# Chunked attention with high/low operands stacked into two matmuls, transposes three steps behind their scores

**Profile.** One profiled execution on the slowest core, in us unless ns is written; L12 is line 12 of the kernel. 1 busy time (PEld: TensorE's weight loads), 2 busy tenths in 40 slices (PEclk: granted clock), 3 DMA queues, 4 the chain that ended last, 5 costly groups with the idle time before them and its releaser, 6 DMA issues.

```text
span 2794.2 us, 34049 instructions
## 1 busy us (share of the span) xinstructions
PE 2703.3 (97%) x12660; PEld 2222.7 (80%) x12660; DVE 1222.6 (44%) x1998; ACT 594.8 (21%) x1091; POOL 797.2 (29%) x450
## 2 busy tenths in 40 slices
PE   6999999989999999999899999999989999999997
PEld 5878888867888888888688888888768888888885
DVE  8225555575222223224745544445573333322225
ACT  3112112122000000001344443344530000000002
POOL 3223333243333333332201111111123333333335
PEclk9999999999999999999999999999999999999998
DMA  3223221111111111111100010011011111111101
GB/s 135 100 88 106 72 69 55 56 53 46 53 45 45 45 45 45 53 53 46 40 25 33 30 39 24 32 39 39 23 38 46 53 53 45 45 46 57 48 30 60
DMA packets 53220, 143.50 MB, mean 51 GB/s; under 512 B 5392, under 2 KB 15776, under 8 KB 53168
## 3 DMA queue, kind: packets, MB, share of 16 engines
q1 hardware_dynamic: 35632, 119.71, 12.4%
q10 hardware_dynamic: 17536, 23.07, 2.4%
HBM read 130.13 MB, written 12.63 MB: 51 GB/s over the span
## 4 chain that ended last, share of the span: by engine, by line
PE 46%; DVE 3%; issue 1%; ACT 1%; POOL 0%; DMA 0%; DVEq 0%; ACTq 0%; POOLq 0%; SPq 0%
PE bank L434 11%; PE bank L435 10%; PE bank L436 10%; PE scores L434 3%; PE scores L435 2%; PE scores L436 2%; PE probs_t L597 2%; PE probs_t L436 1%; PE probs_t L434 1%; PE probs_t L435 1%; DVE full L933 0%; DVE rstd L923 0%; PE bank L648 0%; DVE acc L915 0%; DVE prob L1157 0%
## 5 line engine op out<-in xcount | busy, mean ns | idle before, releaser
L434 PE MATMUL bank<-hn_hi,w_hi 128*128 128x512 f32 x2048 | 813.8, 397 | 23.6 <-DVE hn_lo L938 19.3
L436 PE MATMUL bank<-hn_hi,w_lo 128*128 128x512 f32 x2048 | 802.1, 392 | 0.0
L435 PE MATMUL bank<-hn_lo,w_hi 128*128 128x512 f32 x2048 | 801.1, 391 | 0.0
L352 POOL TENSOR_SCALAR w_hi<-raw 128x1024 fp32r<-128x1024 f32 x212 | 247.2, 1166 | 1933.1 <-PE bank L436 1359.0
L354 POOL TENSOR_TENSOR w_lo<-raw,w_hi 128x1024 fp32r<-128x1024 f32 x212 | 517.7, 2442 | 17.7
L434 PEld LDWEIGHTS bank<-hn_hi,w_hi 128*128 128x128 f32 x2048 | 386.6, 189 | 116.0 <-issue 15.4
L436 PEld LDWEIGHTS bank<-hn_hi,w_lo 128*128 128x128 f32 x2048 | 386.6, 189 | 82.3
L435 PEld LDWEIGHTS bank<-hn_lo,w_hi 128*128 128x128 f32 x2048 | 387.0, 189 | 78.0 <-issue 1.2
L1008 DVE TENSOR_TENSOR full<-bank,atmp 128x512 f32<-128x512 f32 x88 | 60.9, 691 | 715.7 <-ACT atmp L810 714.1
L810 ACT ACTIVATE atmp<-bank 128x512 f32<-128x512 f32 x88 | 52.6, 598 | 1152.5 <-PE bank L436 1152.5
L1017 DVE TENSOR_TENSOR x<-probs_t,x 128x512 f32<-128x512 f32 x240 | 162.7, 687 | 110.5 <-PE probs_t L436 110.3
(11 more groups left out here) (141 smaller groups left out, 3737.0 us busy)
## 6 DMA issues: line engine op xcount, KB each, us to landing
raw<-w_units_in SPq DMA_DIRECT2D x212, 512.0 KB, 3.2
v_raw<-v_scratch ACTq DMA_DIRECT2D x16, 512.0 KB, 4.1
bias<-rel_scratch ACTq DMA_DIRECT2D x8, 640.0 KB, 3.8
x<-x_t_in SPq DMA_DIRECT2D x16, 256.0 KB, 6.5
v_scratch<-atmp ACTq DMA_DIRECT2D x16, 256.0 KB, 2.5
v_scratch<-full ACTq DMA_DIRECT2D x16, 256.0 KB, 2.6
out_t<-x SPq DMA_DIRECT2D x16, 256.0 KB, 2.0
ws_raw<-w_s_t_in ACTq DMA_DIRECT2D x8, 64.0 KB, 1.8
```

Of the source, the lines that this page charges most:

```text
L352: pool.tensor_scalar(w_hi[slot][:, :], raw[r][:, :], 1.0, 1.0, ALU.mult, ALU.mult).then_inc(w_split, 1)
L434: pe.matmul(out, lh, rh, start=start, stop=False)
L435: pe.matmul(out, lh, rl, start=False, stop=False)
L436: last = pe.matmul(out, ll, rh, start=False, stop=stop)
```

**Starting point.**

| what | before |
|---|---|
| time, median of 3 runs | 2794.89 us (2792.25 to 2797.68) |
| time of the profiled execution | 2796.26 us |
| span of the profiled execution | 2794.2 us |
| TensorE (PE) busy | 2703.3 us, 97% |
| VectorE (DVE) busy | 1222.6 us, 44% |
| ScalarE (ACT) busy | 594.8 us, 21% |
| mean granted clock of TensorE | 0.987 |
| the eight pairs of the attention, from the start of the span | about 1385 to 2030 us |
| scores in the attention | 224 products of three matmuls |
| probabilities times values in the attention | 288 products of three matmuls |

**Reference program.**

```python
def chunk_attention(h, w_qkv, rel_bias, w_out):
    """Each CHUNK of queries attends to its own chunk and LEFT_CHUNKS previous chunks."""
    ...
    def one_chunk(c):
        ...
        s = jnp.einsum('bqhd,bkhd->bhqk', qc, kc).astype(jnp.float32) * scale + bias
        valid = kj >= pad - start
        s = jnp.where(valid[None, None], s, -jnp.inf)
        p = jax.nn.softmax(s, axis=-1).astype(vc.dtype)
        return jnp.einsum('bhqk,bkhd->bqhd', p, vc)
    ...
    return o @ w_out
```

**Modification.**

- Scores: the query tile holds, over its 128 partitions, the 64 rows of the high part and the 64 rows of the low part of one head (q2). One matmul multiplies it by the key's high part twice over (k2_hi), one by the key's low part over zeros (k2_lo). That is two matmuls over 128 rows for three over 64.
- Values: the weights hold a head's high part in 64 columns and its low part in the other 64 (v2). One matmul takes pt_hi, one pt_lo, for three. The two halves of the result lie on different partitions: ScalarE moves one half of it to the other partitions (o_move, two instructions at each of the steps 7, 11, 15 and 19), and VectorE adds them (o_add, two instructions), before o_hi and o_lo are made from the sum.
- The query's high and low parts take two instructions for one, the key's high part four for one, the key's low part two for one.
- There are three probability buffers for two, and the transposes of a step come three steps behind its scores (LAG) and stand behind the scores in TensorE's order; a pair takes 20 steps.
- In ScalarE's order within a step, pt_hi stood first and stands behind the exponential now; in VectorE's, pt_lo stood ahead of the bias and row maximum and stands behind them, ahead of the output additions.

The core of the diff:

```diff
-        q_hi = sb("q_hi", [P, SEQ], F32R)
-        q_lo = sb("q_lo", [P, SEQ], F32R)
-        k_hi = sb("k_hi", [P, SEQ], F32R)
-        k_lo = sb("k_lo", [P, SEQ], F32R)
-        vz_hi = sb("vz_hi", [P, BLOCKS, 2, P], F32R)
-        vz_lo = sb("vz_lo", [P, BLOCKS, 2, P], F32R)
+        q2 = sb("q2", [P, 2, SEQ], F32R)
+        k2_hi = sb("k2_hi", [P, 2, SEQ], F32R)
+        k2_lo = sb("k2_lo", [P, 2, SEQ], F32R)
+        v2 = sb("v2", [P, BLOCKS, 2, P], F32R)
         bias = sb("bias", [P, 2, WIN])
-        prob = [sb(f"prob{i}", [P, WIN]) for i in range(2)]
+        prob = [sb(f"prob{i}", [P, WIN]) for i in range(3)]
         pt_hi += [sb("pt_hi1", [P, 2 * WIN // P, P], F32R)]
         pt_lo += [sb("pt_lo1", [P, 2 * WIN // P, P], F32R)]
+        o_side = sb("o_side", [P, 2 * P])
+        o_full = sb("o_full", [P, HALF])
...
-        OUT0 = {11: (0,), 12: (1,), 13: (2,), 14: (3,), 15: (4,), 16: (5,), 17: (6,), 18: (7,)}
-        NEXT_Q = [{8: (0,), 9: (1, 2), 11: (3, 4), 13: (5, 6), 14: (7,)}, {16: (0,), 17: (1, 2, 3), 18: (4, 5)}]
+        OUT0 = {12: (0,), 13: (1,), 14: (2,), 15: (3,), 16: (4,), 17: (5,), 18: (6,), 19: (7,)}
+        NEXT_Q = [{8: (0,), 9: (1, 2), 11: (3, 4), 13: (5, 6), 14: (7,)}, {16: (0,), 17: (1, 2), 18: (3, 4), 19: (5,)}]
+        LAG = 3
+        STEPS = 16 + LAG + 1
...
-                    product(scores[:, SHIFT + at:SHIFT + to], (q_hi[rows, tq], q_lo[rows, tq]), (k_hi[rows, tk], k_lo[rows, tk]),
-                            True, True, qk_done if to == WIN else None)
+                    out = scores[:, SHIFT + at:SHIFT + to]
+                    pe.matmul(out, q2[:, head, tq], k2_hi[:, head, tk], start=True, stop=False)
+                    mm = pe.matmul(out, q2[:, head, tq], k2_lo[:, head, tk], start=False, stop=True)
+                mm.then_inc(qk_done, 1)
...
-                if c % 4 == 0:
-                    ge(pe, o_lo_done, it * 2 + i // 4)
+                if c % 2 == 0:
+                    ge(pe, o_added, it * 8 + c)
...
-                    product(out, (vz_hi[:, key, head, :], vz_lo[:, key, head, :]), parts,
-                            head == 0 and key == both[0][0] and n == 2, head == 1 and q == 1,
-                            pv_done if q == 1 else None)
+                    pe.matmul(out, v2[:, key, head, :], parts[0], start=head == 0 and key == both[0][0] and n == 2, stop=False)
+                    mm = pe.matmul(out, v2[:, key, head, :], parts[1], start=False, stop=head == 1 and q == 1)
+                    if q == 1:
+                        mm.then_inc(pv_done, 1)
...
-                for m in range(19):
-                    if 0 <= m - 2 < 16:
-                        transpose_probs(it, m - 2)
+                for m in range(STEPS):
                     if m < 16:
                         scores_of(it, m)
+                    if 0 <= m - LAG < 16:
+                        transpose_probs(it, m - LAG)
                     for k in V_1.get(m, ()):
                         part(it, "v", 1, k, u + 2, 2)
                     if m in (1, 3):
...
                     for h in range(NH2 if not last else 0):
                         for k in NEXT_Q[h].get(m, ()):
                             part(it, "q", h, k, u + 3, 3)
-                    if m >= 4 and m % 2 == 0:
-                        values(it, m // 2 - 2)
+                    if m >= 5 and m % 2 == 1:
+                        values(it, (m - 5) // 2)
...
-                    p_hi_part(it, name, h, flipped(q_hi[:, toks(h)]), tiled(p_bank(it, name, h)[:, :]), HD ** -0.5)
+                    act.wait_ge(p_done, p_number(it, name, h) + 1)
+                    for head in range(2):
+                        op = act.activation(flipped(q2[rows_of(head), head, toks(h)]),
+                                            tiled(p_bank(it, name, h)[rows_of(head), :]), ACT.Copy, scale=HD ** -0.5)
+                    op.then_inc(p_hi, 1)
+
+                def key_hi(h):
+                    act.wait_ge(p_done, p_number(it, "k", h) + 1)
+                    for to in range(2):
+                        for head in range(2):
+                            op = act.activation(k2_hi[rows_of(head if to == 0 else 1 - head), head, toks(h)],
+                                                p_bank(it, "k", h)[rows_of(head), :], ACT.Copy)
+                    op.then_inc(p_hi, 1)
+
+                def o_move(tiles):
+
+                    act.wait_ge(pv_done, it * 8 + (2 * tiles + 2))
+                    ge(act, o_added, it * 8 + 2 * tiles)
+                    for head in range(2):
+                        act.activation(o_side[rows_of(head), :], bank[3][rows_of(1 - head), head * 2 * P:(head + 1) * 2 * P],
+                                       ACT.Copy).then_inc(o_moved, 1)
 
                 if first:
                     load_bias(0)
                     query_hi(-1, 0)
-                    p_hi_part(it, "k", 0, k_hi[:, toks(0)])
+                    key_hi(0)
                     hi_tiles(2, 1)
                     query_hi(0, 1, "q first")
                 else:
-                    p_hi_part(it, "k", 0, k_hi[:, toks(0)])
-                p_hi_part(it, "k", 1, k_hi[:, toks(1)])
-                for m in range(19):
-                    if 0 <= m - 2 < 16:
-                        s = m - 2
+                    key_hi(0)
+                key_hi(1)
+                for m in range(STEPS):
+                    if 0 <= m - 1 < 16:
+                        s = m - 1
+                        c = slice(s % 3, s % 3 + 1)
+                        act.wait_ge(inv_done, it * 16 + (s + 1))
+                        act.activation(prob[s % 3][:, window(s):], prob[s % 3][:, window(s):], ACT.Copy,
+                                       scale=rowinv[:, c]).then_inc(normed, 1)
+                    if m < 16:
+                        off = window(m)
+                        c = slice(m % 3, m % 3 + 1)
+                        act.wait_ge(neg_done, it * 16 + (m + 1))
+                        act.activation(prob[m % 3][:, off:], prob[m % 3][:, off:], ACT.Exp, bias=negmax[:, c],
+                                       accum_out=rowsum[:, c]).then_inc(exp_done, 1)
+                    if 0 <= m - LAG < 16:
+                        s = m - LAG
                         act.wait_ge(t_done, it * 16 + (s + 1))
                         ge(act, pv_done, it * 8 + (s // 2 - 1))
                         act.activation(pt_tiles(pt_hi, s), tiled(probs_t[:, window(s):WIN]), ACT.Copy
                                        ).then_inc(pt_hi_done, 1)
-                    if 0 <= m - 1 < 16:
-                        s = m - 1
-                        act.wait_ge(inv_done, it * 16 + (s + 1))
-                        act.activation(prob[s % 2][:, window(s):], prob[s % 2][:, window(s):], ACT.Copy,
-                                       scale=rowinv[:, s % 2:s % 2 + 1]).then_inc(normed, 1)
-                    if m < 16:
-                        off = window(m)
-                        act.wait_ge(neg_done, it * 16 + (m + 1))
-                        act.activation(prob[m % 2][:, off:], prob[m % 2][:, off:], ACT.Exp,
-                                       bias=negmax[:, m % 2:m % 2 + 1],
-                                       accum_out=rowsum[:, m % 2:m % 2 + 1]).then_inc(exp_done, 1)
                     if m in (1, 3):
-                        p_hi_part(it, "vt", m // 2, in_heads(vz_hi, m // 2), by_head(p_bank(it, "vt", m // 2)))
+                        p_hi_part(it, "vt", m // 2, v2_part(m // 2, False), by_head(p_bank(it, "vt", m // 2)))
                     if m == 15 and not last:
                         load_bias(it + 1)
-                    if m in (10, 18):
-                        act.wait_ge(pv_done, it * 8 + (4 if m == 10 else 8))
-                        if m == 18 or not first:
-                            act.wait_ge(p_done, p_number(it, "out0" if m == 18 else "out1p", 7) + 1)
-                        act.activation(flipped(o_hi[:, :]), tiled(bank[3][:, :]), ACT.Copy).then_inc(o_hi_done, 1)
+                    if m in (7, 11, 15, 19):
+                        o_move((m - 7) // 4)
+                    if m in (11, 19):
+                        act.wait_ge(o_added, it * 8 + (4 if m == 11 else 8))
+                        if m == 19 or not first:
+                            act.wait_ge(p_done, p_number(it, "out0" if m == 19 else "out1p", 7) + 1)
+                        act.activation(flipped(o_hi[:, :]), tiled(o_full[:, :]), ACT.Copy).then_inc(o_hi_done, 1)
...
-                    p_lo_part(it, "k", h, number, k_lo[:, toks(h)], r32(k_hi[:, toks(h)]))
+                    dve.wait_ge(p_hi, it * 6 + (2 + number))
+                    for head in range(2):
+                        rows = rows_of(head)
+                        op = dve.tensor_tensor(k2_lo[rows, head, toks(h)], p_bank(it, "k", h)[rows, :],
+                                               r32(k2_hi[rows, head, toks(h)]), ALU.subtract)
+                    op.then_inc(p_read, 1)
+
```

(79 more changed lines are left out.)

6 lines of the change are left out of this document (3 added, 3 removed).

**After the run.** Slower: a run takes 4.8% more time than it did.

The changed kernel takes 2929.31 us (median of 4 runs, 2925.77 to 2929.97) against 2793.77 us for the kernel before on the same chip: a ratio of 1.048, 95% interval 1.0462 to 1.0498. It is slower, by 135.5 us; the time lies above the forecast range.

What follows compares the result with a forecast made beforehand. It took the serial chain of ScalarE and VectorE to bound the full steps: a pair takes 88 us, 7 more than before, eight pairs make 56 us, hence 2847 us, 8 times in 10 between 2790 and 2895 us.

Steps and rivals of the forecast that it cites:

- That TensorE bounds the attention before, and would need about 70 us a pair: Attention: TensorE busy 79.36 of 80 us; with 224 score and 288 value matmuls dropped, it alone needs about 70 us.
- the start-up around the 64-row matmuls: Score blocks on TensorE: each loses some 0.2 us of start-up around its 64-row matmuls, 3 us a pair.
- the new order runs exponential, pt_hi, pt_lo, reciprocal and bias in series, 3.45 us a step: Full attention steps: ScalarE and VectorE work in series, 3.45 us with reciprocal; eight steps about 30, near 35 with additions.
- steps 16 to 19 stay TensorE's, 12 us: End of each pair of heads: steps 16 to 19 stay bound by TensorE and take 12 us.
- 2 of overlap: Tail of each pair of heads: about 2 us of overlap, taken off the pair's time.
- the narrow steps: Steps 0 to 7 of a pair: estimated at 26 us, for 21 before.
- the 88 it gives: Whole pair of heads: 88 us, 7 more than before; eight pairs make 56 us.
- o_move and o_add cost a few us a pair: Eight full steps: o_move, o_add, o_hi, o_lo and the query's parts raise about 30 us to near 35.
- The way to the other side: Attention pairs: chain overlaps better or TensorE's fillings absorb it; pairs fall to 77 us, kernel 2763 us; faster given 23%.

**Why the prediction was wrong.**

The direction was right, the time was not: 2847 us were forecast with 2790 to 2895, and 2929.3 us were measured. In short: the main cause is the new order of work within a step, in which the transposed probabilities are split behind the exponential (ScalarE: pt_hi) and behind the bias (VectorE: pt_lo), and TensorE's transposes stand behind the scores. With the order alone put back on the three engines, everything else of the change kept, the kernel took 2836.2 us, 93 us less of the 134 us that it had lost (134 by the 2795.5 us of the kernel before in those comparisons). The rest is the detour of the values' sum through ScalarE and VectorE (o_move and o_add), which cost 55 us in a kernel with the old schedule and the stacked operands, against 22 us that the stacked matmuls gain there without it, and about 8 us for the third step of lag with its third buffer and twentieth step (93 + 8 + 55 - 22 = 134). These are the prices when the parts are undone in this order; with the new schedule in place, the stacked operands and their detour together added only 14 us (2929.3 for 2914.9).

- **That TensorE bounds the attention before, and would need about 70 us a pair.** Right as far as the traces show: it was busy 81.6 of 82.3 us. In the kernel with stacked operands and no detour it was busy 72.2 us a pair. The matmuls of 128 rows start as far apart as those of 64 rows did, 0.17 us for 384 columns and 0.12 us for 256. The Trainium skill, "TensorE: Matmul & The Clock Gate", Part 2, section "Step-by-step: what each phase is for", says of the weight load that its time goes with the columns and the number of rows doesn't matter, and of the matmul that its throughput is a matter of columns alone. The traces agree on both: the pitches are those above, and the weight loads of the scores took 183 to 186 ns with 64 rows and 188 ns with 128 (medians).
- **That the start-up around the 64-row matmuls goes too.** Right. From its first matmul to the next product a full block of scores took 1.07 us before; in the kernel with the stacked operands alone it took 0.69 us. The two dropped matmuls are 0.29 us of that, the remaining 0.09 us and another 0.10 us behind the next matmul were the way back to 128 rows.
- **That the new order runs exponential, pt_hi, pt_lo, reciprocal and bias in series, 3.45 us a step.** This is the step that failed: the mechanism was there, the loop was longer. It was taken as a loop of ScalarE and VectorE alone, with TensorE as a supplier that is always in time. In the trace TensorE is a link of it. The transposes of a step wait for pt_lo of the step before, as one tile holds them (85.9 us of waiting in about six pairs); the bias waits for the transposes, as they free its buffer; and TensorE's fillings, its matmuls for other products, stand behind the transposes and ahead of the next scores. The full steps took 4.0 to 6.4 us, and seven of them 36.2 us where the prediction's figures give 30.6 (35 for eight). With a fourth buffer, which frees the bias from the transposes, the kernel still took 2913.5 us, as the bias then waited 3.25 us for scores behind the fillings. With pt_hi and pt_lo alone put back it took 2881.0 us. So neither link makes the loss by itself. A second tile for the transposed probabilities, which would cut the wait for pt_lo and leave the order as it is, was not tried.
- **That steps 16 to 19 stay TensorE's, 12 us.** Wrong, from the same cause. From the last bias of a pair to the next pair's first it took 37.8 us for 30.5 before. TensorE stood 3.06 us and 1.35 us before two of the last transposes, waiting for pt_lo. The prediction had about 32.4 us for this stretch (one full step, 12 and 18 us, less 2 of overlap). These 5.4 us a pair and the 5.6 us in seven full steps, less 1.0 us in the narrow steps (25.0 us for 26 forecast, and 23.6 before, where it had 21), are the 10 us a pair by which 99.0 us lie above its terms. Those terms add to 89 us and not to the 88 it gives, and 56 us on 2794.9 us make 2851 us and not 2847. Added up rightly they give 2859 us, still 70 us short: the slips don't account for the miss.
- **That TensorE's clock stays.** It was not said, but the sum took it for granted. The granted clock of a pair was 1.00 before and 0.91 after. After waits (3.06 and 1.35 us at the end of a pair) TensorE's matmuls ran at 1.2 GHz: in the kernel with four buffers one and the same filling took 4.31 us at that level and 2.36 us at 2.4 GHz. Two pairs of the changed kernel with the same 390 matmuls took 94.7 us at a mean of 0.96 and 99.0 us at 0.91; the first of these is already 12.4 us above the 82.3 of before, so most of the loss is there without the further fall of the clock. Where TensorE is no longer the bound, a slow filling should cost nothing; here fillings stand in the loop, and it does: the same step of the four-buffer kernel took 5.33 us in a pair where the clock rose within the filling (3.63 us), and 6.24 us where it did not (4.31 us). How much of the loss is the clock's alone was not measured apart.
- **That o_move and o_add cost a few us a pair.** Right in kind, too low in size: they were placed on the chain and priced together with o_hi, o_lo and the query's parts at 5 us in the full steps. Without the two, the kernel with stacked operands and the old schedule fell from 85.4 to 78.8 us a pair: 6.6 us for them alone, 4.4 of it in the full steps. What they cost under the new order was not measured.
- **The way to the other side**, a loop that overlaps better than reckoned, 2763 us: no. Even with the whole old schedule the stacked operands took 2828.1 us.

Why could the stacked matmuls not bring the 11 us a pair that the prediction reckoned TensorE to save? With the old order no step whose pt_hi and pt_lo are of full width took less than 3.33 us, the time of exponential, pt_hi, pt_lo, bias and maximum one behind the other, and before the change the full steps came 4.0 us apart on average (28.2 us for seven). There was about 0.7 us a step to be had before ScalarE and VectorE became the bound. Without the detour a pair fell from 82.3 to 78.8 us, by 3.5 us, and the detour's 6.6 us took more than that back.

The Trainium skill, "PSUM — Partial Sum Buffer", section "Engine vs sequencer instructions", says that the queues of ScalarE and VectorE are strictly first in, first out. The trace of the changed kernel agrees: TensorE's last score matmul started at 1621.00 us, and it then stood idle until 1622.87 us for pt_lo. Its source, the transposes of the step before, had been there since about 1619.5 us, but pt_hi stood behind an exponential for which ScalarE had waited 2.18 us.

**What to carry to other kernels.**

Before work is taken off the bounding engine, measure the floor that the other engines' chain sets (here 3.33 us a step for 4.0 us of TensorE): at most the difference can be gained, and an instruction added to that chain lengthens the step (the detour's four, 1.7 us of work, cost 1.4 us at step 6 and 2.1 us at step 10). An order within a step is a set of edges between engines: for each engine write down what stands behind each wait, its fillings too, and follow the loop through all of them, before taking one engine for a supplier that is in time. More lag and more buffers did not help here: the third step of lag with its buffer cost 8 us under the old order, and a fourth buffer gave back 16 us under the new one. A single-buffered tile (the transposed probabilities) still tied each step to the next; that doubling it would help is argued, not shown.

**What the runs showed of the hardware that was not expected.**

An instruction on 64 partitions took as long as on 128 with the same columns. The key's low part took 689 ns on 64x512 (changed kernel) and 691 ns on 128x512 (before), its high part 592 and 598 ns. Splitting an operand by head therefore doubled the time on ScalarE and VectorE, and filling both halves of the key's high part took four instructions, 2.4 us for 0.6.

Matmuls of 64 rows had a price beside their own pitch, on the way out: in the kernel before, the first matmul of 128 rows behind them started 0.21 us after the last one, and the second 0.33 us after that, where in the kernel with stacked operands and the old schedule the same two starts lie 0.12 and 0.23 us on.
